# The sample's projection in four row groups beside the prompt's first tile, other places for the key pages, and the state copy moved

## The edit

Tile 0's products go to four row groups of 32 partitions in PSUM (k modulo 4), each the sum of two k; VectorE adds the four groups (`sum_sample`) before ScalarE scales them. The products of tile 0 and tile 1 alternate by column piece. SyncE loads three pieces of `w_in`, x and the page table, then waits for the sample's queries and starts the key pages, with the other three pieces and the constants between the first ten pages. `PAGES` has a fifth place in each tile, behind `rotate`, and other counts: tile 0 now has 23 pages, tile 1 13, tile 2 18, tiles 3 to 7 33 each, tile 8 37. The head transposes and the rounding of a tile come earlier in the next tile. The two stores of the state rows go from `attend_new` to step 42 of the first turn of `attend_prompt`, also on GpSimd's queue.

```diff
-        PAGES = [(0, 0, 0, 8)] + [(8, 7, 8, 8)] * TILES
+        PAGES = [(4, 6, 5, 5, 3), (0, 0, 0, 8, 5), (4, 0, 0, 8, 6)] + [(6, 5, 8, 8, 6)] * (TILES - 3)
+        PAGES.append((8, 6, 9, 8, NPG - sum(map(sum, PAGES)) - 31))
+        at = lambda n, c: 2 * c + n if n < 2 else 6 * n + c
...
+                load_w(0)
+                load(1)
                 eng.dma_start(table[:, :], io["page_table"].rearrange("b (o n) -> o (b n)", o=1)).then_inc(table_loaded, 16)
+                load_w(1)
+                load_w(2)
                 eng.wait_ge(table_loaded, 16)
                 eng.wait_ge(sbq_stored, 16)
+                for m in range(NPG):
+                    key_page(m)
+                    if m in (2, 5, 8):
+                        load_w(m // 3 + 3)
+                    if m == 9:
+                        load_constants()
+                    for n in range(2, NTILE):
+                        if m == (10 if n == 2 else FIRST[n - 1][1]):
+                            load(n)
...
+                def product(n, c):
+                    R, u, (a, b), m = rows(n), n % 2, COLS[c], at(n, c)
...
+                        if n == 0:
+                            r0 = 32 * (k % 4)
+                            mm = eng.matmul(pp[r0:r0 + NB, m % 4, 0:b - a], xTs[:, k, :], w[:, k, a:b], start=k < 4, stop=k >= 4)
+                        else:
+                            mm = eng.matmul(pp[0:R, m % 4, 0:b - a], xT[:, u, k, 0:R], w[:, k, a:b], start=(k == 0), stop=(k == KT - 1))
...
+                x_transposes(0)
+                for c in range(6):
+                    product(0, c)
+                    if c == 0:
+                        x_transposes(1)
+                    if c == 5:
+                        x_transposes(2)
+                    product(1, c)
...
+                def sum_sample(c):
+                    (a, b), bank = COLS[c], at(0, c) % 4
+                    out = pj[0:NB, 0, a:b]
+                    eng.wait_ge(proj_done, at(0, c) + 1)
+                    eng.tensor_copy(out, pp[0:NB, bank, 0:b - a])
+                    for r in range(1, 4):
+                        eng.drain()
+                        ins = eng.tensor_tensor(out, pp[32 * r:32 * r + NB, bank, 0:b - a], out, ALU.add)
+                    ins.then_inc(summed, 1)
+
                 save_xT(0)
                 row_rstd(0)
+                sum_sample(0)
+                save_xT(1)
+                row_rstd(1)
+                sum_sample(1)
+                reduce_all(0, 0)
...
+                sum_sample(4)
+                rotate(0)
+                sum_sample(5)
+                save_xT(2)
+                reduce_all(0, 4)
+                save_turned(0, range(4))
+                rotate(1)
...
+                for n in range(3, NTILE):
+                    reduce_all(n, 0)
+                    save_turned(n - 1, (0, 1))
+                    reduce_all(n, 1)
+                    save_turned(n - 1, (2, 3))
+                    reduce_all(n, 2)
                     if n + 1 < NTILE:
                         save_xT(n + 1)
                     rotate(n)
+                    if n < TILES:
+                        reduce_all(n, 4)
                 save_turned(TILES, range(4))
+                reduce_all(TILES, 4)
...
+                        if zero(N) and s == 42:
+                            eng.dma_start(io["win_s_out"][:, 0:WINDOW - 1, :], io["state"][:, 1:WINDOW, :]).then_inc(state_stored, 16)
+                            eng.dma_start(io["win_s_out"][:, WINDOW - 1, :], io["win_new"]).then_inc(state_stored, 16)
...
-                eng.dma_start(io["win_s_out"][:, 0:WINDOW - 1, :], io["state"][:, 1:WINDOW, :]).then_inc(outs_stored, 16)
-                eng.dma_start(io["win_s_out"][:, WINDOW - 1, :], io["win_new"]).then_inc(outs_stored, 16)
```

More of the change, by code:

```diff
@@ L141, in project @@
         qb = sb("sb_q_rows", [P, 2, 512])
+        xTs = sb("x_sample_turned", [P, KT, NB])
         sbq = qb[0:NB, 1, :]
@@ L155, in project @@
         turned, turned_saved, sbq_scaled, sbq_stored = map(sem, ("turned", "turned_saved", "sbq_scaled", "sbq_stored"))
-        multiplied, reduced, rounded = map(sem, ("keys_multiplied", "keys_reduced", "turned_rounded"))
+        multiplied, reduced, rounded, summed = map(sem, ("keys_multiplied", "keys_reduced", "turned_rounded", "sample_summed"))
         PARTS = ([(0, 4, SCALE)], [(0, 2, 1.0), (2, 4, SCALE)], [(0, 2, SCALE), (2, 4, 1.0)], [(0, 2, 1.0)])
@@ L162, in project @@
         ident = g["ident"]
-        PAGES = [(0, 0, 0, 8)] + [(8, 7, 8, 8)] * TILES
-        FIRST = [[sum(map(sum, PAGES[:n])) + sum(PAGES[n][:k]) for k in range(5)] for n in range(NTILE)]
+        PAGES = [(4, 6, 5, 5, 3), (0, 0, 0, 8, 5), (4, 0, 0, 8, 6)] + [(6, 5, 8, 8, 6)] * (TILES - 3)
+        PAGES.append((8, 6, 9, 8, NPG - sum(map(sum, PAGES)) - 31))
+        FIRST = [[sum(map(sum, PAGES[:n])) + sum(PAGES[n][:k]) for k in range(6)] for n in range(NTILE)]
         pages = lambda n, k: range(FIRST[n][k], FIRST[n][k + 1])
+        at = lambda n, c: 2 * c + n if n < 2 else 6 * n + c
         with nc.Block() as block:
@@ L189, in key_page, with load_w @@
                     eng.dma_start(kr[:, m % KR], io["cache_sb"][bass.ds(page * P, P), 0, :]).then_inc(k_loaded[m % KR], 16)
+                def load_w(c):
+                    a, b = COLS[c]
+                    eng.dma_start(w[:, :, a:b], wv[:, :, a:b]).then_inc(w_loaded[c], 16)
                 load(0)
@@ L193, in _ @@
                 wv = io["w_in"][0].rearrange("(k p) n -> p k n", p=P)
[L194 to L197, removed]
-                eng.dma_start(table[:, :], io["page_table"].rearrange("b (o n) -> o (b n)", o=1)).then_inc(table_loaded, 16)
-                for h in range(8):
-                    eng.dma_start(gqk[:, h, :], io["g_q"][0].partition_broadcast(P)).then_inc(c_loaded, 16)
@@ L201, in _, with load_constants @@
[L201 to L205, removed]
+                def load_constants():
+                    for h in range(8):
+                        eng.dma_start(gqk[:, h, :], io["g_q"][0].partition_broadcast(P)).then_inc(c_loaded, 16)
+                    for r in range(3):
+                        for j in range(2):
+                            eng.dma_start(gqk[:, 8 + 2 * r + j, :], io["g_k"][0, r].partition_broadcast(P)).then_inc(c_loaded, 16)
+                    eng.dma_start(rot[:, 0], io["c_rot"][TILES].rearrange("p (a e) -> p a e", a=2)).then_inc(c_loaded, 16)
+                    eng.dma_start(rot[:, 1:NTILE], io["c_rot"][0:TILES].rearrange("n p (a e) -> p n a e", a=2)).then_inc(c_loaded, 16)
@@ L206, in _ @@
+                load_w(0)
+                load(1)
+                eng.dma_start(table[:, :], io["page_table"].rearrange("b (o n) -> o (b n)", o=1)).then_inc(table_loaded, 16)
+                load_w(1)
+                load_w(2)
                 eng.wait_ge(table_loaded, 16)
                 eng.wait_ge(sbq_stored, 16)
[L208 to L215, removed]
+                for m in range(NPG):
[7 more added lines that the diff above has]
+                            load(n)
@@ L267, in store_rows @@
                     eng.dma_start(io["win_p"][t0:t0 + R, :] if n else io["win_new"], k2).then_inc(kv_stored, 16)
-                    eng.wait_ge(proj_saved, 6 * n + 6)
+                    eng.wait_ge(proj_saved, at(n, 5) + 1)
                     eng.dma_start(io["sb_p"][t0:t0 + R, :] if n else io["sb_s"], pj[0:R, u, SBK0:PROJ]).then_inc(sb_stored, 16)
@@ L288, in round_turned, with save @@
                         ins.then_inc(rounded, 1)
[L290 to L296, removed]
+                def save(n, c):
+                    R, u, (a, b) = rows(n), n % 2, COLS[c]
+                    if c == 0:
+                        if n >= 2:
                             eng.wait_ge(sb_stored, 16 * (n - 1))
@@ L299, in _, with square_heads @@
                             eng.wait_ge(roped, n - 1)
[L300 to L312, removed]
+                        eng.wait_ge(x_rstd, n + 1)
+                    if n == 0:
+                        eng.wait_ge(summed, c + 1)
+                        src = pj[0:R, u, a:b]
+                    else:
+                        eng.wait_ge(proj_done, at(n, c) + 1)
+                        src = pp[0:R, at(n, c) % 4, 0:b - a]
+                    eng.activation(pj[0:R, u, a:b], src, ACT.Copy, scale=ss[0:R, u, 1:2]).then_inc(proj_saved, 1)
+                    if n == 0 and c == 0:
+                        eng.drain()
+                        eng.activation(sbq, pj[0:R, u, SBQ0:SBK0], ACT.Copy, scale=SCALE).then_inc(sbq_scaled, 1)
+                        eng.wait_ge(sbq_scaled, 1)
+                        eng.dma_start(io["sbq_s"], sbq).then_inc(sbq_stored, 16)
+                def square_heads(n):
+                    R, u = rows(n), n % 2
                     eng.drain()
@@ L320, in _, with root_heads @@
                     eng.activation(graw[0:R, (n - 1) % NTILE, :], pj[0:R, u, GATE0:GATE0 + 24], ACT.Copy)
```

(117 more changed lines are left out.)

## The program it belongs to

```python
p = rms_norm(x, g_attn) @ w_in          # x: 1024 prompt rows, then 8 sample rows; w_in: 1024 x 2840
q = rope(rms_norm(p[..., :512], g_q), pos)
k = rope(rms_norm(keys_of(p), g_k), pos)   # three branches, two heads each
# stick-breaking, for each sample sequence: its query against 4096 cached keys
z = einsum('bthd,bshd->bhts', q_sb, k_cached) * HEAD_DIM ** -0.5
# an output: the last 512 rows of the window state, moved by one
window_sample = concat([state_nsa_window, new_window_rows], axis=1)[:, 1:]
```

## The kernel as it stood

| what | value |
| --- | --- |
| time, median of 3 runs | 2556.6 us (2553.5 to 2563.56) |
| the profiled execution: its time | 2565.99 us |
| its span | 2564.4 us |
| TensorE busy, whole span | 2274.3 us (89%) |
| VectorE busy | 1213.3 us (47%) |
| GpSimd busy | 712.9 us (28%) |
| TensorE busy, 0 to 420 us | 379.8 us |
| GpSimd busy, 0 to 420 us | 337.4 us |

### Profiler output for the unedited kernel

One profiled execution on the slowest core, in us unless ns is written; L12 is line 12 of the kernel. 1 busy time (PEld: TensorE's weight loads), 2 busy tenths in 40 slices (PEclk: granted clock), 3 DMA queues, 4 the chain that ended last, 5 costly groups with the idle time before them and its releaser, 6 DMA issues. The chain is left out here.

```text
span 2564.4 us, 44988 instructions
## 1 busy us (share of the span) xinstructions
PE 2274.3 (89%) x13982; PEld 1856.0 (72%) x13982; DVE 1213.3 (47%) x1851; ACT 798.7 (31%) x1362; POOL 712.9 (28%) x780
## 2 busy tenths in 40 slices
PE   8999994798886768899899889697999999999998
PEld 2444442698883457677766677486999999999998
DVE  1778775233333246566566666663111111145554
ACT  2122221233330035545455555322111111133332
POOL 1998985565523512122122211000000000000000
PEclk9999997599998879878789999898999999999999
DMA  7688886644448463555265523322111111122200
GB/s 261 204 263 266 253 260 207 148 123 115 113 99 245 89 168 105 145 139 138 80 165 145 136 92 99 110 81 91 46 49 45 45 49 45 46 74 75 73 32 26
DMA packets 322185, 317.03 MB, mean 124 GB/s; under 512 B 132354, under 2 KB 230060, under 8 KB 321668
## 3 DMA queue, kind: packets, MB, share of 16 engines
q1 hardware_dynamic: 255124, 240.17, 31.6%
q0 software_dynamic: 18448, 46.72, 7.5%
q10 hardware_dynamic: 48432, 27.93, 3.9%
HBM read 283.00 MB, written 36.44 MB: 125 GB/s over the span
## 5 line engine op out<-in xcount | busy, mean ns | idle before, releaser
L234 POOL TENSOR_TENSOR key_products<-key_pages,sb_q_rows 128x512 f32<-128x512 f32 x256 | 341.0, 1373 | 83.4 <-DMA key_pages<-in_cache_sb_kv 54.9
L382 PE MATMUL pp<-w_in_sb,xT_sb 128*128 128x512 f32 (+3 forms) x864 | 357.8, 575 | 6.3 <-DMA w_in_sb<-in_w_in 6.3
L2084 PE MATMUL pg<-h_turned_hi,w_gu_hi 128*128 128x344 f32 x1056 | 338.2, 320 | 9.9 <-DVE h_turned_lo L2132 9.9
L2086 PE MATMUL pg<-h_turned_hi,w_gu_lo 128*128 128x344 f32 x1056 | 338.1, 320 | 0.0
L2085 PE MATMUL pg<-h_turned_lo,w_gu_hi 128*128 128x344 f32 x1056 | 337.9, 320 | 0.0
L382 PEld LDWEIGHTS pp<-w_in_sb,xT_sb 128*128 128x128 f32 (+1 forms) x864 | 157.5, 184 | 197.4 <-issue 190.2
L2195 POOL DMA_DIRECT2D out_y_prompt<-y_rows x32 | 17.5, 546 | 905.3 <-DVE y_rows L2253 905.3
L1012 POOL TENSOR_SCALAR late<-late 128x128 f32<-128x128 f32 (+3 forms) x64 | 105.3, 1645 | 525.5 <-DVE late L1259 525.4
L2127 DVE TENSOR_TENSOR w_gu_lo<-late,w_gu_hi 128x512 fp32r<-128x512 f32 x88 | 60.9, 692 | 401.9 <-ACT w_gu_hi L2097 401.9
L2213 PE MATMUL py<-w_down_hi,act_hi 128*128 128x256 f32 x704 | 202.6, 288 | 16.6 <-DVE w_down_lo L2270 16.6
L2084 PEld LDWEIGHTS pg<-h_turned_hi,w_gu_hi 128*128 128x128 f32 x1056 | 199.4, 189 | 10.3 <-issue 9.7
(11 more groups left out here) (297 smaller groups left out, 4757.2 us busy)
## 6 DMA issues: line engine op xcount, KB each, us to landing
key_pages<-in_cache_sb_kv SPq DMA_DIRECT2D x256, 256.0 KB, 3.1
late<-in_cache_sb_kv SPq DMA_DIRECT2D x256, 256.0 KB, 3.0
late<-in_w_gate_up SPq DMA_DIRECT2D x88, 256.0 KB, 2.9
late<-in_cache_nsa_kv POOLq DMA_DIRECT2D x256, 64.0 KB, 2.6
late<-in_cache_nsa_kv SPq DMA_DIRECT2D x256, 64.0 KB, 2.5
late<-in_w_down SPq DMA_DIRECT2D x4, 2816.0 KB, 11.1
w_in_sb<-in_w_in SPq DMA_DIRECT2D x5, 2048.0 KB, 17.3
scratch_T_hi<-turned_hi ACTq DMA_DIRECT2D x8, 896.0 KB
```

The source lines that it names most:

```text
L234: eng.tensor_tensor(prod[:, m % PR], kr[:, m % KR], qb[:, b % 2], ALU.mult).then_inc(multiplied, 1)
L382: mm = eng.matmul(pp[0:R, m % 4, 0:b - a], xT[:, u, k, 0:R], w[:, k, a:b], start=(k == 0), stop=(k == KT - 1))
L2084: eng.matmul(pg[:, e, c, 0:CW], w_hi[:, h, j, :], hT_hi[:, k, cols], start=k == 0, stop=False)
L2086: mm = eng.matmul(pg[:, e, c, 0:CW], w_lo[:, h, j, :], hT_hi[:, k, cols], start=False, stop=k == KT - 1)
```

## Measured

The kernel now needs 1.6% more time.

The changed kernel took 2596.61 us (median of 4; 2594.91 to 2598.2), the kernel before 2555.05 us beside it: a ratio of 1.0156, 95% interval 1.0132 to 1.018. It is slower by some 42 us, where 21 us less were forecast. The two profiled executions are 32.1 us of span apart (2564.4 and 2596.5 us); that of before was one of the longer ones of its kernel, so 9.5 us of the 41.6 us between the medians cannot be placed in these two traces.

What follows compares the result with a forecast made beforehand. The prediction took two projection chains, GpSimd's key pages and TensorE's products, tied by VectorE's program order, as what must get shorter. It summed 2556.6 - 17 (projection) - 4 (state copy) to about 2536 us, range 2519 to 2551.

Steps and rivals of the forecast that it cites:

- 17 us less: Projection: stage shorter by 17 us, all of it reaching the end because the next stage begins behind it.
- a chain with a pace of its own: Projection, GpSimd: 256 pages at 1.44 us with waits, 369 us, ending near 409 us, 16 us earlier.
- a tie between this chain and TensorE's: Projection: VectorE reduces pages between tile work in program order, so neither chain runs far ahead; both must get shorter.
- The early start: Projection: pages come after three weight pieces instead of all six, x and constants; first page near 32 us.
- some 8 us: Projection start: given back because the three later weight pieces share transfers with the first ten pages.
- The rival of the forecast: Projection: slower case, 2571 us, chance 0.08; late sample sums hold TensorE and extra pages lengthen the stage.
- that the sample's sums, in order between late pages, hold TensorE up: Projection start, VectorE order: first part of the slower case, 2571 us; no separate size given, chance of slower 0.08.
- two extra pages in each of five tiles: Projection, tiles 3 to 7: slower case's second part, 2.9 us a tile, five times; chance of slower 0.08.
- TensorE's products: Projection: sample's products took about 26 us alone; four row groups may overlap, with a prompt tile running between them.
- near 65 us: Projection, TensorE: end of the first prompt tile, instead of 77.9 us.
- The state copy: Sample's attention: without the 4088 KB copy ahead in GpSimd's queue, first gathers land sooner, worth about 4 us.
- Nothing that lasts: Prompt's attention: the state copy moved there should cost nothing lasting.

Runs made afterwards that it cites:

- the other repairs: Changed kernel with constants early, each tile's x one tile sooner and the state copy in eight pieces: 2560.63 us, ratio 1.0004 to the kernel before.
- all of these repairs: Constants early, x early, state copy in eight pieces, plus the sample's last sum and second prompt tile's x ahead of the sample's rotate: 2553.02 us, ratio 0.9986.

## Looking back

### Why the prediction was wrong

**The main cause.** The projection became 28.7 us longer (446.1 to 474.8 us), where 17 us less were forecast; that is nearly the whole of the 32.1 us between the two traces. The forecast took GpSimd's 256 pages as a chain with a pace of its own, 1.44 us a page, that one may simply start sooner; it named VectorE's program order as a tie between this chain and TensorE's, and put no time to it. That step failed: GpSimd has that pace only while VectorE comes round to the pages. From the first page at 28.1 us to 137.9 us GpSimd did 35 pages in 110 us, 3.1 us a page; the remaining 221 then ran at 1.48 us a page. At 137.9 us it was 23 pages behind the kernel before, and 23 x 1.44 = 33 us. The last page was done 39.6 us later than before (464.6 and 425.0 us). The stage lost 28.7 us and not 39.6, since in the kernel before it went on for 21.1 us behind the last page, and in the changed one for 10.2 us.

**The early start: right, and worth nothing.** The first page was forecast for 32 us and came at 28.1, 27.4 us sooner than before. Here the term that failed is "some 8 us" for the transfers that it shares: the three waits behind the later weights were 12.0 us and that behind the constants 17.3 us. All of the head start was gone at 81.8 us, with 19 pages done in both kernels. With the constants put ahead of the pages and nothing else changed, the first page came at 46.4 us, the twentieth started at 79.2 us instead of 82.3, and the stage was 3.4 us shorter, of the 17.3. The same loads have to come in before the stage is in its stride, and their order mostly moved the wait.

**What was not in the sum.** Two orders in the new kernel that the forecast did not follow:

- From the third prompt tile on, SyncE loads each tile's x one tile later in its list of pages than before, and ScalarE squares it, as before, ahead of scaling the tile in hand. So ScalarE waited 21.6 us for the third prompt tile's x, VectorE 10.2 us for ScalarE, and GpSimd 11.2 us for VectorE. With x one tile sooner the stage was 14.1 us shorter and the time 2581.8 us (2596.6 with the change as it was).
- VectorE summed the sample's last column piece and scaled the second prompt tile's x behind the sample's whole rotation. In the changed kernel TensorE waited 17.1 us for this, then VectorE 7.9 us for TensorE; with x and the constants early these waits were still 12.9 and 8.8 us. With the two ahead of the rotation, on top of the other repairs, the stage was another 8.0 us shorter.

The rival of the forecast (2571 us) had two parts. The first, that the sample's sums, in order between late pages, hold TensorE up, is the second point here. The second, two extra pages in each of five tiles at 2.9 us, shows with all of these repairs in place: from the third to the eighth prompt tile TensorE took 237.7 us, before 225.6 us, 12.2 us more. The rival had neither x nor the constants.

**TensorE's products: right, and lost in the next wait.** The four row groups do overlap: the sample's five pieces of 512 columns took 11.2 us instead of 36.3 us. The Trainium skill, TensorEngine Tiling (Array Packing), section Theoretical Speedup, gives up to four times for a small dimension of at most 32; this trace shows 3.2 times. The forecast took two marks of the kernel before wrongly: the sample's products at 26 us, which is four of their six pieces (all six took 40.2 us), and the end of the first prompt tile at 77.9 us, when two of its pieces were still to come; it ended at 99.3 us. The forecast had that tile end near 65 us; it ended at 81.1 us, 18.2 us sooner than before, behind a wait of 8.8 us for the second prompt tile's x, whose load stood behind the constants and page 10. Then TensorE stood for the 17.1 us named above, and the second prompt tile started at 98.3 us instead of 99.2. From there the pages set the pace. What the row groups are worth by themselves no run shows, since none puts the old products back.

**The state copy.** Taking it from ahead of the gathers was put at 4 us and gave 6.1 us (133.5 to 127.4 us; 133.8 us with the copy put back). "Nothing that lasts" amid the prompt's attention was wrong in the trace: the value pages that another queue loads beside the single copy of 4088 KB landed after 24 us where they take 3, and TensorE stood for 21.25 us. The net of it is small: with only the copy put back in its old place the kernel took 2592.2 us, 4 us less, with overlapping intervals, and the attention was 709.1 us in place of 715.0. With only the copy cut into eight pieces the kernel took 2582.7 us, 13.9 us less, again with overlapping intervals; the attention was 691 to 700 us in the three executions with pieces. The Trainium skill, DMA: Bandwidth & Descriptors, section Issuing engines are not separate DMA queues, says that transfers of all issuing engines run on the same DMA engines and interleave; the value pages' 24.0 us beside another engine's copy agree. How much of a stop TensorE wins back through its clock stays open.

**What adds up.** Of the 28.7 us, x early gave 14.1, the constants 3.4 (17.6 together with x), VectorE's order 8.0; 3.1 us are left, which no run pins down. The traces point to the list of pages. With all three repairs the third prompt tile came 3.1 us sooner than before, but with 36 pages done instead of 46, and the two more pages in each later tile made TensorE 9.1 us late at the eighth. At the end the last heads were stored only 0.6 us later than before; the page results, whose store went out at 428.4 us, ahead of the heads, now went out at 439.8 us, behind them. Whether the old counts would win the 3.1 us, or more, is not shown.

### What to carry to other kernels

When an engine that works in program order serves two chains, starting one of them sooner gained nothing here, because its turns in that order were not there too: count, for each stretch, how many items of the long chain the shared engine takes between two pieces of the other work, and what those pieces wait for. When a load moves in a queue, look for who reads it first, and what that engine has to do behind it: a load one tile later became a wait of 21.6 us in ScalarE's order and half of the loss. A large copy that nobody waits for can hold back the small loads that somebody does: here one of 4088 KB stood beside a wait of 21.25 us, and eight of 511 KB left none over 4.4 us. And before the end of a row in a merged timeline is taken for the end of a tile, count its records: the row that seemed to end the second tile held four of its six pieces.

### What was not expected of the hardware

- Loads of the constants, 14 of 32 KB and two of 64 and 512 KB, took 7.6 to 17.7 us each to land, and from 50 to 60 us all transfers together moved 23 to 33 GB/s, at a DMA share of 0.09 to 0.13. The issue of the page behind them held SyncE for 10.69 us, where one takes 0.33 us.
- TensorE's granted clock was 0.50 (the lower level, 1.2 GHz) from 65 to 70 us of the changed kernel, when it had no work, and 0.79 on the mean of 60 to 140 us, when it was busy for 46.5 of the 80 us; before, busy for 73.7 of them, it was 0.96.
